# Column halves in the output projection, unnormalised queries, eight experts sent ahead and three late value tiles in a hybrid decoder layer

### What is the reference?

```python
x = x + hybrid_mixer(rmsnorm(x, norm1_g), w_in, ...)      # concat(a, u, c) @ w_out
x = x + peer(rmsnorm(x, norm2_g), peer_wq, peer_keys, peer_u, peer_v)

def chunk(xc):                                             # 128 tokens, xc = rmsnorm(x)
    q = (xc @ wq).reshape(PEER_CHUNK, PEER_HEADS, 2, PEER_QDIM // 2)
    sub = jnp.einsum("thcd,hcnd->thcn", q, keys)
    s_top, i_top = lax.top_k(sub, PEER_TOPK)               # 16 of 128, twice
    cand = s_top[:, :, 0, :, None] + s_top[:, :, 1, None, :]
    sel_s, sel_i = lax.top_k(cand.reshape(..., 256), PEER_TOPK)
    i1 = jnp.take_along_axis(i_top[:, :, 0], sel_i // PEER_TOPK, axis=-1)
    i2 = jnp.take_along_axis(i_top[:, :, 1], sel_i % PEER_TOPK, axis=-1)
    eid = i1 * N_KEYS + i2
    g = jax.nn.softmax(sel_s, axis=-1)
    act = jax.nn.gelu(jnp.einsum("thkd,td->thk", u_tab[eid], xc), approximate=False)
    return jnp.einsum("thk,thkd->td", g * act, v_tab[eid])
```

### What was edited?

- The output projection writes the two column halves of its 64 tokens to the two halves of the partitions (128 x 512 in place of 128 x 1024), and takes the convolution's part without a copy.
- The queries of PEER are made from the sum times the gain without the inverse root; the root comes later, as a scale of the exponential and in the copy that spreads h2 over both halves (two matmuls).
- For the first pair of heads the first eight experts are picked and their gathers issued before the other eight are picked. Six gathers leave at once.
- The value matmuls of tiles 5, 6 and 7 move from the prologue into slots 0 to 6; the queries of the second pair move to slots 7 to 11.
- The places of the gathers and of the PSUM jobs follow from new rules, and the filling steps stand elsewhere.

```diff
+LATE = [5, 6, 7]
+KEY_ROWS, VALUE_ROWS, QUERY_ROWS = (0, 1, 2, 3), (4, 5, 6, 7), (8, 9)
+OPEN, SHUT = 8, 12
+AHEAD_OF = 8
+def row_places():
+    place, before, loads, count, last = [], [], [], {}, {}
+    for g in range(PIECES * SLOTS):
+        free = KEY_ROWS + VALUE_ROWS * (g >= OPEN) + QUERY_ROWS * (g < SHUT)
+        b = min(free, key=lambda i: (last.get(i, -1), g >= 2, -i if g < 2 else i))
+        place.append(b)
+        before.append(last.get(b))
+        last[b] = g
...
+AT_ONCE = len(KEY_ROWS + QUERY_ROWS)
+def gathers_after():
+    after, g = [[] for _ in range(PIECES * SLOTS)], AT_ONCE
+    for x in range(PIECES * SLOTS):
+        while g < PIECES * SLOTS and (ROW_BEFORE[g] is None or ROW_BEFORE[g] <= x):
+            after[x].append(g)
+            g += 1
...
 def query_steps(s, p):
+    steps = [("query", s, p, b) for b in range(QUERY_STEPS)] + [("copy_query", s, p)] + [("spread", s)] * (p == 0)
+    steps += [("turn_query", s, p), ("copy_turned", s, p), ("match", s, p), ("copy_match", s, p)]
+    chosen = [("choose", s, p, i) for i in range(CHOOSE)]
+    return steps + chosen[:4] + [("norm2", s)] * (p == 0) + chosen[4:]
...
-ROOM = {"scores": 2, "turn_probs": 1, "norm2": 9, "copy_h2": 2, "copy_query": 2}
+ROOM = {"scores": 2, "turn_probs": 1, "combine": 3, "add_x": 3, "turn_h2": 3, "copy_query": 1, "turn_query": 2, "match": 99}
...
+    ahead = [x for n in AHEAD for x in (keys_of(n) + [("key_sums", n), ("key_norm", n)] + (values_of(n) + [("value_out", n)] if n not in LATE else []))]
...
     def fill(room):
         while room and ahead:
+            step = ahead[0]
+            if step[0] == "key" and step[2] == 0 and step[1] > AHEAD[0]:
+                turn_keys(step[1] - 1)
+            ahead.pop(0)
             steps.append(step)
             room -= 1
             while ahead and ahead[0][0] not in ("key", "value"):
                 step = ahead.pop(0)
                 steps.append(step)
+                if step[0] == "key_norm":
+                    turn_at[step[1]] = len(steps) + 10
...
     for step in attention_steps(0) + query_steps(0, 0):
         steps.append(step)
         if step == ("w_out", 0, KT - 1):
             steps.append(("split_x", TT - 1))
+        fill(ROOM.get(step[0], 0))
+        turn_keys()
+    turn_keys(TT - 1)
...
+    spread([x for n in LATE for x in values_of(n) + [("value_out", n)]], 0, 7)
+    spread(query_steps(0, 1), 7, 12)
...
-    mixer = attention_steps(1) + query_steps(1, 0)
-    spread(mixer, 2, SLOTS - RING - 1)
+    spread(attention_steps(1) + query_steps(1, 0), 8, SLOTS - AHEAD_OF - 1)
...
             def gather(g):
-                if g % TOPK == 0:
-                    pool.wait_ge(expert_ready, g // TOPK + 1)
+                if g == 0:
+                    pool.wait_ge(expert_ready, 1)
+                elif g == TOPK // 2:
+                    pool.wait_ge(expert_ready, 2)
+                elif g % TOPK == 0:
+                    pool.wait_ge(expert_ready, g // TOPK + 2)
+                b, before = ROW_PLACE[g], ROW_BEFORE[g]
+                if before is not None:
+                    pool.wait_ge(summed, before + 1)
+                elif b in QUERY_ROWS:
                     pool.wait_ge(*full("query", 0, 0))
+                else:
+                    pool.wait_ge(*full("key" if b in KEY_ROWS else "value", TT - 1))
...
             def choose(s, p, part):
-                if s == p == 0 and part == CHOOSE - 1:
-                    for g in range(FIRST + RING // 2):
+                if s == p == 0 and part == 3:
+                    for g in range(AT_ONCE):
                         gather(g)
...
             def project_out(s, i):
-                for half in range(2):
-                    last = pe.matmul(place(*job)[:, half * HALF:(half + 1) * HALF], mixed[:, k].rearrange("p c t -> p (c t)"),
-                                     w_out[:, k, half * HALF:(half + 1) * HALF], start=(i == 0), stop=(i == KT - 1))
+                x = mixed_a[:, k] if k < HEADS else conv_out[:, k - HEADS, s]
+                for n in range(HALVES):
+                    last = pe.matmul(place(*job)[n * T:(n + 1) * T, 0:HALF], x, w_out[:, k, n * HALF:(n + 1) * HALF], start=(i == 0), stop=(i == KT - 1))
...
+            def spread(s):
+                for n in range(HALVES):
+                    last = pe.matmul(place("spread", s)[:, n * HALF:(n + 1) * HALF], spread2[:, n], scaled[:], start=True, stop=True)
+                pe.matmul(place("rms_sum", s)[:, 0:1], ident_dup[:], rms2_part[:], start=True, stop=True).then_inc(fills("rms_sum", s), 1)
...
             def norm2(s):
+                dve.tensor_scalar(at, place("rms_sum", s)[:, 0:1], 1.0 / D, RMS_EPS, ALU.mult, ALU.add).then_inc(rms2_asked, 1)
                 dve.wait_ge(rms2_root, s + 1)
+                dve.tensor_scalar(h2[s][:], place("spread", s)[:], at, None, ALU.mult).then_inc(h2_ready, 1)
```

More of the change, by code:

```diff
@@ L62 @@
 CHOOSE = 7
-RING = 8
-FIRST = 2
 DIAGS = 4
 AHEAD = [4, 5, 6, 7]
+LATE = [5, 6, 7]
+KEY_ROWS, VALUE_ROWS, QUERY_ROWS = (0, 1, 2, 3), (4, 5, 6, 7), (8, 9)
+ROWS = len(KEY_ROWS + VALUE_ROWS + QUERY_ROWS)
+OPEN, SHUT = 8, 12
[8 more added lines that the diff above has]
+        last[b] = g
+        count[b] = count.get(b, 0) + 1
+        loads.append(count[b])
+    return place, before, loads
+ROW_PLACE, ROW_BEFORE, ROW_LOADS = row_places()
+AT_ONCE = len(KEY_ROWS + QUERY_ROWS)
[5 more added lines that the diff above has]
+            g += 1
+    return after
+GATHERS_AFTER = gathers_after()
+QUERY_ROWS_DONE = max(g for g in range(PIECES * SLOTS) if ROW_PLACE[g] in QUERY_ROWS) + 1
 W_OUT_STEPS = list(range(DA // P, KT)) + list(range(DA // P))
 HALF = 512
+HALVES = D // HALF
 QUERY_STEPS = 4
@@ L129, in prologue, with turn_keys @@
     steps += tile(3, ("ln_var",), ("token_rms", 3))
[L131 to L140, removed]
+    ahead = [x for n in AHEAD for x in (keys_of(n) + [("key_sums", n), ("key_norm", n)] + (values_of(n) + [("value_out", n)] if n not in LATE else []))]
+    turn_at = {}
+    def turn_keys(n=None):
+        for m in sorted(turn_at):
+            if m == n or len(steps) >= turn_at[m]:
+                steps.append(("turn_k", m))
+                del turn_at[m]
     def fill(room):
         while room and ahead:
-            step = ahead.pop(0)
-            split_tokens()
+            step = ahead[0]
+            if step[0] == "key" and step[2] == 0 and step[1] > AHEAD[0]:
+                turn_keys(step[1] - 1)
+            ahead.pop(0)
             steps.append(step)
@@ L162, in prologue @@
     for step in attention_steps(0) + query_steps(0, 0):
-        if step[0] == "combine_norm":
-            turn_keys(0)
         steps.append(step)
-        fill(ROOM.get(step[0], 0))
-        turn_keys(1)
-        split_tokens()
         if step == ("w_out", 0, KT - 1):
             steps.append(("split_x", TT - 1))
[L171 to L182, removed]
+        fill(ROOM.get(step[0], 0))
+        turn_keys()
+    turn_keys(TT - 1)
+    return steps
 PROLOGUE = prologue()
@@ L213, in psum_jobs, with add @@
             "ln_var": "T", "scores": "W", "turn_probs": "W", "outputs": "T", "combine": "T", "turn_a": "T",
-            "w_out": "W", "turn_h2": "W", "query": "T", "turn_query": "T", "match": "T"}
-    count, jobs = {w: 0 for w in places}, {}
-    for step in EVERY_STEP:
+            "w_out": "W", "spread": "W", "turn_h2": "T", "query": "T", "turn_query": "T", "match": "T", "rms_sum": "W"}
+    until = {"key": "key_norm", "value": "value_out", "scores": "exp", "turn_probs": "copy_probs", "outputs": "scale", "combine": "combine_norm",
+             "turn_a": "copy_a", "w_out": "add_x", "spread": "norm2", "rms_sum": "norm2", "turn_h2": "copy_h2", "query": "copy_query",
+             "turn_query": "copy_turned", "match": "copy_match"}
+    jobs, turns = {}, {}
+    free_from = {(w, i): -1 for w in places for i in range(places[w])}
+    def add(at, job):
+        w = kind[job[0]]
+        i = min(range(places[w]), key=lambda i: free_from[w, i])
+        assert free_from[w, i] <= at, (job, "has no free place")
+        jobs[job] = (w, i, turns.get((w, i), 0))
+        turns[w, i] = jobs[job][2] + 1
+        free_from[w, i] = EVERY_STEP.index((until[job[0]],) + job[1:]) if job[0] in until else at
+    for at, step in enumerate(EVERY_STEP):
         name = step[0]
@@ L265, in build @@
     over = Memory(nc, at, mem.at)
-    places = [over.sb(f"rows{i}", [P, 2 * D]) for i in range(RING)]
+    places = [over.sb(f"rows{i}", [P, 2 * D]) for i in range(8)]
     rows = places[0:2] + places[4:6] + places[2:4] + places[6:8]
@@ L295, in build @@
     over = Memory(nc, at, x_ahead_at)
-    rows += [over.sb(f"rows{RING + i}", [P, 2 * D]) for i in range(FIRST)]
+    rows += [over.sb(f"rows{i}", [P, 2 * D]) for i in QUERY_ROWS]
     at = mem.at
@@ L329, in build @@
     at = mem.at
[L330 to L331 removed]
+    x_hi[0] = mem.sb("x_hi0", [P, KT, P], F32R)
+    mixed_a = Memory(nc, at, mem.at).sb("mixed_a", [P, HEADS, T])
```

(44 more changed lines are left out.)

161 lines of the change are left out of this document (79 added, 82 removed).

### Where does the old version spend its time?

The page is one execution under the profiler, slowest core; times in us unless marked ns, Lnnn a source line. Parts: engine busy times, 40 slices in busy tenths (PEclk is TensorE's granted clock), DMA queues, the critical chain, the costliest instruction groups (busy, mean ns, idle before and its releaser), DMA issues.

```text
span 624.8 us, 5539 instructions; the slowest of 8 cores (614.2 to 624.8 us)
## 1 busy us (share of the span) xinstructions
PE 447.2 (72%) x1721; PEld 207.4 (33%) x1726; DVE 326.5 (52%) x784; ACT 217.0 (35%) x554; POOL 170.9 (27%) x165
## 2 busy tenths in 40 slices
PE   3795899889998469757886765765766666566565
PEld 2585678655684124324221310210221121000000
DVE  3875836431362575652477357448537436643333
ACT  4622113431313364571235334232422423422222
POOL 3110021100136233432433433332233333333310
PEclk9997999899999959987798965865565685655556
DMA  8876760740039999999999999999999999999993
GB/s 235 286 249 233 218 253 2 265 139 2 0 114 300 346 339 335 346 318 331 311 339 329 340 336 338 340 314 343 328 339 332 317 345 336 344 341 336 312 345 154
DMA packets 27181, 173.80 MB, mean 278 GB/s; under 512 B 3984, under 2 KB 4112, under 8 KB 9104
## 3 DMA queue, kind: packets, MB, share of 16 engines
q0 software_dynamic: 18432, 134.23, 64.1%
q1 hardware_dynamic: 8720, 39.22, 18.9%
HBM read 172.91 MB, written 0.52 MB: 278 GB/s over the span
## 4 chain that ended last, share of the span: by engine, by line
DMA 47%; PE 28%; DVE 9%; ACT 6%; issue 6%; POOL 1%; SPq 1%; another core or an unknown queue 1%; DVEq 0%; POOLq 0%; ACTq 0%
DMA rows<-in_table,expert 45%; PE out_ps L692 9%; PE out_ps L806 6%; DVE rows L1251 4%; PE turn_ps L663 4%; PE wide_ps L749 3%; DMA w_kv<-in_w_kv 3%; PE turn_ps L727 2%; PE wide_ps L671 1%; ACT act_out L974 1%; ACT diag L977 1%; PE turn_ps L770 1%; SPq L483 1%; ACT L972 1%
## 5 line engine op out<-in xcount | busy, mean ns | idle before, releaser
L806 PE MATMUL out_ps<-rows,diag 128*64 128x512 f32 x512 | 206.8, 901 | 140.1 <-ACT diag L977 139.4
L1251 DVE CUSTOM_DVE_ANT_0 rows<-rows,h 128x1024 f32<-128x1024 f32 x128 | 156.4, 1226 | 167.7 <-DMA rows<-in_table,expert 166.8
L604 POOL DMA_INDIRECT rows<-in_table,expert x128 | 143.6, 1122 | 274.0 <-PE out_ps L806 245.1
L806 PEld LDWEIGHTS out_ps<-rows,diag 128*64 128x64 f32 x512 | 33.6, 178 | 276.2 <-ACT diag L977 269.8
L972 ACT ACTIVATE act_out<-act_in 128x1 f32<-128x1 f32 x128 | 25.9, 202 | 255.9 <-DVE act_in L1251 255.8
L609 POOL TENSOR_TENSOR group_r<-group_r,minus_half 128x8 f32<-128x8 f32 x11 | 18.5, 1683 | 109.7 <-DVE group_r L1103 109.5
L977 ACT ACTIVATE diag<-ident_dup,act_out 128x64 f32<-128x64 f32 x128 | 44.5, 348 | 4.2
L692 PE MATMUL out_ps<-w_hi,x_hi 128*128 128x512 f32 x80 | 33.8, 422 | 14.0 <-DVE w_kv_lo L1166 12.7
L974 ACT ACTIVATE act_out<-act_out,gate 128x1 f32<-128x1 f32 x128 | 37.7, 294 | 4.3
L692 PE MATMUL out_ps<-w_kv_lo,x_hi 128*128 128x512 f32 x80 | 32.2, 402 | 0.0
L692 PE MATMUL out_ps<-w_hi,x_t_lo 128*128 128x512 f32 x80 | 32.1, 402 | 0.0
(11 more groups left out here) (162 smaller groups left out, 499.4 us busy)
## 6 DMA issues: line engine op xcount, KB each, us to landing
wq_pair<-in_wq SPq DMA_DIRECT2D x3, 2048.0 KB, 11.9
w_conv<-in_w_conv SPq DMA_DIRECT2D x5, 1024.0 KB, 11.6
w_kv<-in_w_kv SPq DMA_DIRECT2D x8, 512.0 KB, 12.0
x_tok<-in_x_tok SPq DMA_DIRECT2D x8, 512.0 KB, 11.7
w_out<-in_w_out SPq DMA_DIRECT2D x1, 4096.0 KB, 16.1
wq_late<-in_wq SPq DMA_DIRECT2D x2, 2048.0 KB, 14.3
x_t<-in_x_t SPq DMA_DIRECT2D x5, 512.0 KB, 13.4
w_q<-in_w_q SPq DMA_DIRECT2D x1, 2048.0 KB, 24.9
```

What stands on the lines that cost most here:

```text
L604: pool.indirect_dma_start(rows[buffer][:], None, table, bass.IndirectOffsetOnAxis(ap=expert[:, g:g + 1], axis=0)).then_inc(gathered[buffer ...
L806: last = pe.matmul(sum_place(g // SLOTS, half), diag[g % DIAGS][:], rows[rows_at(g)[0]][:, D + half * HALF:D + (half + 1) * HALF], start=F ...
L1251: dve.tensor_tensor_reduce(out=row[:, 0:D], in0=row[:, 0:D], in1=h2[g // SLOTS][:], scale=1.0, scalar=0.0, op0=ALU.mult, op1=ALU.add, accu ...
```

### How fast was the old version?

| | before |
|---|---|
| median time | 617.5 us (617.5, 617.5, 633.79) |
| span of the profiled execution | 624.8 us on the slowest core (614.2 to 624.8) |
| TensorE busy | 447.2 us (72%) |
| VectorE busy | 326.5 us (52%) |
| ScalarE busy | 217.0 us (35%) |
| GpSimd busy | 170.9 us (27%) |
| gathers | 128, 134.23 MB, 64.1% of the 16 DMA engines' span |
| chain that ended last | DMA 47%, of it the gathers 45%; TensorE 28% |

### What was expected?

The prediction took the kernel before to be bound by the expert gathers from about 182 us, with DMA engines 99 to 100% busy. It summed 617.5 + 8 (later start) + 6 (hole) = 631 us, range 615 to 644.

### Faster or slower?

The edit cost 5.1% of the run time.

The changed kernel takes 649.6 us (649.02 to 650.88, 4 runs) against 617.5 us before: a ratio of 1.051, 95% interval 1.0488 to 1.0532, or some 32 us more. The range on record ended at 644. Some executions run with one die at a lower granted clock and take some per cent longer; the ratios leave them out, and where such an execution was profiled the gathers are read on the cores of the other die.

What follows compares the result with a forecast made beforehand.

Steps and rivals of the forecast that it cites:

- a later start of the gathers: Start of the expert gathers: by a count along the new order, the data stream begins some 8 us later.
- Only the start of the stream and holes in it count: Expert gathers from about 182 us: DMA engines 99 to 100% busy to the end, nothing after that to gain.
- The projection on column halves saves 6.5 us: Output projection ahead of the gathers: 32 instructions in about 13.7 us should take half, saving 6.5 us.
- The choosing gets about 3 us shorter: Choosing of experts before the first gather: picking in halves saves about 3 us.
- Three value tiles of 5.5 us leave the prologue: Prologue ahead of the gathers: three value tiles, at 5.5 us each, are removed from it.
- TensorE waits about 4 us each time at the turn of the keys of tiles 5 and 6: Turns directly ahead of the next tile's first key matmul: TensorE waits for sums, root and product, about 4 us each.
- Choosing at 184 us, first gather at 190: End of the prologue: counted along the new order, choosing at 184 and first gather at 190, against 170.0 and 181.1 before.
- All of key tile 7 and its norm stand ahead of the choosing: Before the copy and choosing of the first experts: key tile 7 and its norm are added, 5.5 + 4 us.
- A hole of 5 to 8 us from the late values: Gathers 8 to 11 wait for value tile 7: about 39 us against 32 of transfers, 5 to 8 idle.
- If the norms hide and the values come in time, 608 us: Strongest opposite case: key norms hidden, values done before eight gathers land; stream 8 us earlier, no hole; no separate chance given.

Runs made afterwards that it cites:

- all these orders mended: Changed kernel with key tile 6 in free bank, turns later, choosing before key tile 7's norm, values behind key tile 7, tile 6 split later, third-pair weights early: 1.0018.
- the early weights alone: Changed kernel with one number changed (SHUT 12 to 6), so the third pair's weights are asked for after slot 1, not slot 7: 1.0559.
- the run with all orders mended: Changed kernel with second bank, turns later, choosing before key tile 7's norm, values behind key tile 7, tile 6 split later, third-pair weights still late: about 1.005, two runs.

### Why was the prediction right in its direction and wrong in its size?

The forecast was 631 us, 13.5 us more than before, in a range of 615 to 644. Measured were 649.6 us, 32 us more. The forecast put 8 us on a later start of the gathers and 6 us on a hole in them; measured were 18.1 us and, on the median core, 11 us of standstill more than before.

The main cause: the stream of 128 gathers, which keeps the DMA engines 99% busy from 370 to 610 us both before and after, starts 18.1 us later (first gather at a median of 195.8 us against 177.7), because the new order puts more work, and waits of TensorE and VectorE, in front of the choosing of the first experts. With all these orders mended at once the first gather left at 169.6 us and the ratio to the kernel before fell from 1.051 to 1.0018. The second part is the standstill behind the first gather: from 210 to 370 us the DMA engines stood still for 12.4 us against 1.4. The two make some 29 of the 32 us, an estimate from the traces; the rest stays open.

Step by step:

- Only the start of the stream and holes in it count: right. From 370 to 610 us the profiled core moved 334 GB/s before and 336 after. When the first gather was brought forward by 25.3 us, with the late values and weights already moved, the whole came forward by 27 us.

- The projection on column halves saves 6.5 us: right, 7.2 us instead of 13.75. The Trainium skill, TensorEngine Tiling (Array Packing), Key Properties, says that different tiles of the array can run matmuls in parallel; this trace agrees: 16 instructions of 64 output partitions took 3.65 us, and each still lasted 592 ns (median), as each of the full width did before. The saving was real and bought nothing, since 7.20 us of standstill on TensorE followed it.

- The choosing gets about 3 us shorter: right. From its beginning (192.41) to the first gather (199.41) it took 7.0 us, 11.1 before (170.0 to 181.1). Of the 11.1 some 1.7 us were the sums and the product of a key norm that stood inside it, so the halves are worth about 2.4 us.

- Three value tiles of 5.5 us leave the prologue: they did, but two of them had not stood in front of the choosing. Before, VectorE began to choose at 170.0 us, and the matmuls of key tile 6, value tile 6 and key tile 7 ran from 169.6 us on, beside it, those of value tile 7 behind them. In the changed kernel key tiles 6 and 7 both stand ahead of the choosing, and only value tile 5 has gone from there. The forecast's terms name key tile 7 alone. As they are listed, 26 us go and 17.5 come, which would be an earlier start. The later one that was forecast rests on a count along the new order that is not written out, so the right direction of the start does not follow from the terms given.

- TensorE waits about 4 us each time at the turn of the keys of tiles 5 and 6, because the turn stands ahead of the next key matmul: the place was right, the cause wrong, and the first wait larger, the second smaller than 4 us. The trace shows 7.20 and 2.56 us. With the turns moved away and nothing else the ratio was 1.0495, and the waits of 7.30 and 2.67 us stood ahead of the key matmul itself, released by the step that reports the bank of the keys drained. With key tile 6 in a free second bank as well the ratio fell to 1.0304. The values of a tile used to stand between two key tiles and covered the norm; moved away, they left key tiles back to back on one PSUM bank, and each must wait until squares, sums, root and product have emptied it. The Trainium skill, PSUM — Partial Sum Buffer, Summary: rules for kernel authors, advises for reading PSUM while a matmul runs to "Target a **different bank**"; the two runs agree, at 1.9 points or 12 us. The first wait was longer than the forecast, because ScalarE and VectorE first had the split of tile 7, the sum with x and its squares to do (153.48 to 157.16 us) before ScalarE squared the keys of tile 5 (157.27).

- Choosing at 184 us, first gather at 190: missed by 8.4 and 9.4 us on the profiled core; this is the step that failed first. Beside key tile 6, three of its terms can be read. The split of tile 6, now directly behind the values of tile 4, held ScalarE for its load and with it the copy of the probabilities: TensorE stood 4.98 us at 130.54, and I had not looked at that line of the diff; in the run with all orders mended that wait was 1.33 us. The wait at tile 5 was 3 us longer than priced. And after each of these standstills TensorE ran at the lower of its two levels for a while: from 153 to 169 us the granted clock was 0.68, in the part behind the wait, from 161.4 to 166 us, 0.50, where from 141 to 153 us it had been 1.00; six key matmuls took 2.56 us where 1.39 is their time at full clock. The Trainium skill, TensorE: Matmul & The Clock Gate, What's actually happening, gives 1.2 GHz for the idle state of the gate, out of 2.4; the trace agrees.

- All of key tile 7 and its norm stand ahead of the choosing: right, and dear. In the changed kernel the match ended at 178.05 and the choosing began at 192.41. With the first part of the choosing ahead of that norm the first gather came 8.6 us earlier and the ratio fell to 1.0415.

- A hole of 5 to 8 us from the late values: its first half was right, its size too small, and what follows it missed. The first dot product came 12.4 us behind the first gather (forecast 13), the ninth gather 39.6 us (forecast 39). On the profiled core the DMA engines stood 9.1 us between 220 and 250 us and 3.1 between 270 and 280. I priced one wait; three stand in a row. The late values hold the ninth gather; the weights of the third pair, asked for after slot 7 instead of slot 1, hold TensorE 5.74 us in slot 9, and 15.05 us once the values are out of the way; and the queries of the second pair, now in slots 7 to 11, hold the seventeenth. With the values put back behind key tile 7 the ratio was 1.0475, with the early weights alone 1.0559, with both 1.0457, none of them clear of 1.051; the distance from first to seventeenth gather fell with both from 74.4 to 68.6 us, with the early weights alone not at all.

- If the norms hide and the values come in time, 608 us: no run came to that. With all these orders mended the first gather left at 169.6 us, 8 us earlier than before the change, and the ratio was 1.0018 (0.9999 to 1.0037). Of the lead some 5 us went into standstill more than before (from 210 to 370 us 6.5 on the median core against 1.4; 5.7 of it at 240 to 250 us on the profiled one), and the rest is open; the kernel before has no trace beside this run. So nearly all of the 5.1% comes from the new order of the work. The new forms of the arithmetic (column halves, unnormalised queries, eight experts ahead) were in all runs, and what they are worth by themselves was not measured. That the last hole comes from the queries in slots 7 to 11 is read from the trace and not tested.

### What carries over to other kernels?

Where a stream of transfers runs at full rate to the end, follow the first transfer through both kernels, and add the time in which the transfer engines stand still behind it: here the two were some 29 of 32 us, and an engine's saved time counts only if it moves one of them. When work leaves a stage, look first whether it stood on the path that is to get shorter: two of the three value tiles did not. Before filler work is taken out from between two jobs that share one buffer, see what it was covering: the wait behind it belongs to the buffer, and moving the next step (1.0495) did not remove it, where a second buffer did (1.0304). And when one wait has been taken away and the time does not move, look for the next in line before calling the first one harmless.

### What did the runs show that I had not expected?

A copy on ScalarE can tie TensorE to the arrival of the first expert. The values of three tiles, all placed in front of the first sum, did not all run in TensorE's idle 15 us: the first tile did, the second started at 215.82 us, after 13.42 us of waiting, once ScalarE had finished the weight of the first expert (214.75 to 215.10) and then copied the first tile out of its bank (from 215.01). The Trainium skill, PSUM — Partial Sum Buffer, Engine vs sequencer instructions, calls the queues of ScalarE, VectorE and GpSimd strict FIFO; this trace agrees, with the copy directly behind the weight in ScalarE's timeline. One bank and one engine in order were enough to hold 48 of the 72 matmuls back.
